# Turning the gathered rows for the next expert: four 128x128 transposes, or sixteen 64x64 products with the identity

## The chip, the cores and the metric

One NeuronCore of a Trainium2 chip runs the whole program. The metric is the device time of one execution in microseconds (us), lower is better. The kernel before took 1175.18 us (median of 3 runs, 1174.42 to 1177.99).

## The reference

A transformer block on 512 tokens of width 1024, all in float32: a mixer (stick-breaking attention, an RWKV-7 recurrence, gates and output projections), and then a mixture of experts with 32 experts. The change lies in the second part, whose meaning is this:

```python
def hierarchical_moe(h, w_group, w_router, w_up1, w_up3, w_down):
    ...
    group_sel = jnp.argmax(group_logits, axis=-1)
    ...
    top_p, top_i = lax.top_k(jax.nn.softmax(in_group, axis=-1), TOP_K_IN_GROUP)
    ...
    for e in range(N_EXPERTS):
        hid = jax.nn.silu(t @ w_up1[e]) * (t @ w_up3[e])
        y = y + combine[:, e:e + 1] * (hid @ w_down[e])
```

Each token goes to two of the 32 experts. `t` is the normed and modulated state: `h = rmsnorm(x) * (1 + sc2) + sh2`.

## The kernel before

The kernel is written by hand, one program for each engine, with semaphores between them; nothing reorders it. Its last stage works through the experts in blocks of up to 64 tokens (`CAP = 64`). There are 30 blocks in a loop over three sets of buffers, and two more behind the loop. More blocks than that would be run only if an expert had more than 64 tokens.

TensorE (the code under `@block.tensor`) does this for each block, in this order, while the weights of later experts stream in from memory:

1. `pick_rows` (L1877): gathers the tokens of the *next* block out of `x1` with a product. The stationary operand is `pick_w[:, t, :]` (128 tokens x 64 slots), the moving operand is 512 of the 1024 columns of `x1`, in four steps over the tokens. It is done for two halves `hf` of the columns; half 0 lands in the PSUM partitions 0 to 63, half 1 in 64 to 127, so the two use different column halves of the array. In float32 each product is two instructions in the trace.
2. `turn_hidden` (L1917): two transposes of the hidden activations of the *current* block.
3. `turn_rows` (L1887): turns the gathered rows so that the model dimension lies on the partitions. It waits for `picked_out`, that is for ScalarE's copy of the picked rows from PSUM to `picked` in SBUF (L868). It then raises `hg_done`.
4. `expert_down` (L1923): the down projection of the current block (L1930).
5. `expert_up` (L1905): the up projection of the next block (L1913). It waits for `hg_ready`, raised by VectorE after eight instructions (L1314) that scale and shift the turned rows into `hgT`.

The column index of the model dimension is read as `8*q + k`: partition `q` of `hgT[:, k, :]` holds column `8*q + k`. Before the change half 0 gathers the columns with `k` = 0 to 3 and half 1 those with `k` = 4 to 7 (runs of 4 neighbours out of every 8), so that one transpose of `picked[:, i::4]`, 128 rows by 128 columns, gives two of the eight planes.

Ahead of the loop stands the routing. VectorE works out which token goes to which slot and raises `sel_made` with L1295; TensorE meanwhile does `idle_products` (L1851), whose results nobody reads, and then the first `pick_rows` and `turn_rows`.

Other lines that the prediction reads, all on TensorE:

- `mod_columns` (L1421), early in the kernel: products whose stationary operand is a slice of every eighth column, 128 partitions by 64 columns, and whose moving operand is one column of ones. A `mod_columns(j)` is eight such products into one column half of the array; `j` alternates the half. L1429 are transposes of a slice of every eighth column, 128x128.
- the chunked recurrence: products of 64x64 operands in the quadrants of the array, stationary operand stored without gaps. L1655 and L1638 use only the two quadrants on the diagonal (partitions `a` to outputs `a`, for `a` = 0 and 64), L1679 and L1691 all four, in turn.

L1412 (`mod_rows`) and L1603 (`attention_output`) are large products that stand next to them.

Of the kernel before, what the change touches and what calls it, by code (L numbers as in the profile page):

```python
# [16 lines left out]
ALU = mybir.AluOpType  # L17
# [3 lines left out]
P = 128  # L21
T = 512
D = 1024
KD = D // P
# [10 lines left out]
CAP = 64  # L35
# [82 lines left out]
def build(nc, x, c, w_mod, b_mod, gains, w_in, gate_bias, shift_mu, w0, w_decay_up, a0, w_iclr_up, w_gate_up,  # L118
# [3 lines left out]
    with ctx:  # L122
# [39 lines left out]
        ps = ctx.enter_context(nc.psum_tensor("ps", [P, 8, 512], F32))  # L162
        psf = ps[:, :, :].rearrange("p b n -> p (b n)")

        def K(name):
            a, w = CONST[name]
            return cst[:, a:a + w]

        def V(name, i=None, n=1):
            a, w = PAR[name]  # L170
            return par[:, a:a + w] if i is None else par[:, a + i:a + i + n]

        def S(i, n=1):
            return arena[:, i:i + n, :].rearrange("p a b -> p (a b)")

        def S4(i):
            return arena[:, i, :].rearrange("p (f t) -> p f t", f=FT)
# [29 lines left out]
        x1 = S(s_x1, 2).rearrange("p (t n) -> p t n", t=NT)  # L207
# [19 lines left out]
        pick_w = S(14, 1)[:, 1536:1792].rearrange("p (t s) -> p t s", t=NT)  # L227
        picked = S(13, 1)[:, 1024:1536]
        hgT = S(12, 1)[:, 0:512].rearrange("p (k s) -> p k s", k=KD)
# [77 lines left out]
        UP_BANK, DOWN_BANK = (2, 3, 6), (4, 5, 7)  # L307
# [617 lines left out]
        def _(dve):  # L925
            links = [0]

            def link(ins):
# [4 lines left out]
            TT, TS, STT, CP = (nc.vector.tensor_tensor, nc.vector.tensor_scalar, nc.vector.scalar_tensor_tensor,  # L933
                               nc.vector.tensor_copy)
# [191 lines left out]
            for n in range(5 * FT):  # L1126
                k, f = n // FT + 1, n % FT
# [182 lines left out]
            def rows_turned_in(count):  # L1310
                dve.wait_ge(hg_done, count)
                for k in range(KD):
                    at = P * (k % 4) + CAP * (k // 4)
                    last = TS(hgT[:, k, :], ps[:, 0, at:at + CAP], V("A1", k), V("SH1", k), ALU.mult, ALU.add)  # L1314
                last.then_inc(hg_ready, 1)

            def pick_of_block(steps_before):
# [5 lines left out]
                TT(pick_w, slot_tmp[:, 0:NT, :], slot_tmp[:, NT:N2, :], ALU.add).then_inc(sel_made, 1)  # L1323

            rows_turned_in(1)
            dve.wait_ge(idx_done, 1)
            where = rt[:, 360:360 + MAXB]
# [34 lines left out]
            with dve.Fori(0, steps) as it:  # L1362
                for u in range(NSET):
                    expert_dve(u, it)
                    rows_turned_in(NSET * it + (u + 2))
                    TS(block_no[:, :], block_no[:, :], 1.0, None, ALU.add).then_inc(sel_step, 1)
                    pick_of_block(2 * NSET * it + (2 * u + 3))
            expert_dve(0, steps)
            rows_turned_in(NSET * steps + 2)
            expert_dve(1, steps)  # L1370

# [27 lines left out]
        def _(pe):  # L1399
            mm, tr = nc.tensor.matmul, nc.tensor.transpose  # L1400
            ident = K("ident")
# [76 lines left out]
            for n, (_, _, m_) in enumerate(proj_tiles):  # L1478
                b = group()
                pe.wait_ge(w_split, n + 1)  # L1480
                for k in range(KD):
# [6 lines left out]
                    last = mm(ps[0:m_, b, :], lo, h_hi[:, k, :], start=False, stop=(k == KD - 1))  # L1488
# [44 lines left out]
            for n in range(3 * NCH):  # L1533
# [5 lines left out]
                for f in range(FT):  # L1539
                    last = tr(ps[0:64, n % 6, P * f:P * f + P], S4(src)[:, f, C * cc:C * cc + C], ident)  # L1540
# [93 lines left out]
            for f in range(FT):  # L1634
# [18 lines left out]
                for cc in range(NCH):  # L1653
                    for a in (0, HD):
                        last = mm(ps[a:a + HD, 4 + f % 2, C * cc:C * cc + C], AR[a:a + HD, f, cc, 0, :],  # L1655
                                  chk[s_B][a:a + HD, f, cc, :], start=True, stop=True, skip_group_check=True)
# [9 lines left out]
            def other_half(f, cc, a):  # L1666
                return a if (f + cc) % 2 == 0 else HD - a
# [55 lines left out]
            for k in range(KD):  # L1723
                last = mm(ps[:, 3, P:P + NG + E], K("ones"), shift_wr[:, k, :], start=(k == 0), stop=(k == KD - 1),
                          skip_group_check=True)
            last.then_inc(modc_turned, 1)

            for cc in range(NCH):
                at = 256 * (cc % 4 // 2)
                for f in range(FT):  # L1730
                    bank = HP_BANK[2 * (cc // 4) + (f + cc) % 2]
                    for a in (0, HD):
                        q = other_half(f, cc, a)
                        last = mm(ps[q:q + HD, bank, at + HD * f:at + HD * f + HD], chk[s_Mak][a:a + HD, f, cc, :],
                                  tok[s_Vt][a:a + HD, cc, f, :], start=True, stop=True, skip_group_check=True)
# [3 lines left out]
            for cc in range(NCH):  # L1739
# [8 lines left out]
                if cc:  # L1748
                    pe.wait_ge(st_evac, cc)
                    for f, a in fa:  # L1750
                        o = other_half(f, cc, a)
                        last = mm(ps[o:o + HD, 4 + f % 2, HD * (f // 2):HD * (f // 2) + HD], AR[a:a + HD, f, cc, 0, :],
                                  cur[a:a + HD, HD * f:HD * f + HD], start=True, stop=True, skip_group_check=True)
# [3 lines left out]
                for f, a in fa:  # L1757
                    i = other_half(f, cc, a)
                    last = mm(ps[a:a + HD, 4 + f % 2, 256 + HD * (f // 2):256 + HD * (f // 2) + HD], chk[s_XT][i:i + HD, f, cc, :],
                              Zs[i:i + HD, HD * f:HD * f + HD], start=True, stop=True, skip_group_check=True)  # L1760
# [10 lines left out]
                for f in range(FT):  # L1771
                    for step in range(3):
                        for a in (0, HD):
                            if step < 2 and cc < NCH - 1:
                                turn, rows_, cols = (tok[s_Bt], sa, slice(HD * f, HD * f + HD)) if step == 0 else (
                                    tok[s_Kt], tok[s_Vt][:, cc, f, :], slice(0, HD))
                                last = mm(ps[a:a + HD, 6, HD * f:HD * f + HD], turn[a:a + HD, cc, f, :], rows_[a:a + HD, cols],
                                          start=(step == 0), stop=(step == 1), skip_group_check=True)
                                if (f, step, a) == (FT - 1, 1, HD):
                                    last.then_inc(st_done, 1)  # L1780
                            if step > 0 or cc:
# [3 lines left out]
                                last = mm(ps[HD - a:2 * HD - a, yb, HD * f:HD * f + HD], turn[a:a + HD], moved[a:a + HD],  # L1785
                                          start=(step == (0 if cc else 1)), stop=(step == 2), skip_group_check=True)
# [18 lines left out]
            for f in range(KD):  # L1805
# [4 lines left out]
                for k in range(FT):  # L1810
                    last = mm(ps[:, f % 4, :], orw[k // 2][:, k % 2, P * f:P * f + P], S4(s_y)[:, k, :], start=(k == 0), stop=(k == FT - 1))  # L1811
# [24 lines left out]
            for t in range(NT):  # L1836
                w = chunk("WO1", KD)
                for k in range(KD):
                    last = mm(ps[:, t, :], merged[:, k, P * t:P * t + P], w[:, k, :], start=(k == 0), stop=(k == KD - 1))  # L1839
                last.then_inc(y_done, 1)  # L1840
            arrived(pe, "WO0")
            for t in range(NT):
                w = chunk("WO0", KD)
                for k in range(KD):
# [4 lines left out]
                    last = mm(ps[:, 4 + t, :], merged[:, k, P * t:P * t + P], w[:, k, :], start=(k == 0), stop=(k == KD - 1))  # L1849
                last.then_inc(y_done, 1)  # L1850
            def idle_products(count):  # L1851

                for _ in range(count):
                    mm(ps[:, 1, :], K("ones"), cst[:, 0:512], start=True, stop=True, skip_group_check=True)
# [9 lines left out]
            def ranks(t0):  # L1864

                pe.wait_ge(oh_ready, t0 // 2 + 1)
                mm(ps[:, 4, E * t0:E * (t0 + 2)], K("before"), oh[:, t0:t0 + 2, :], start=(t0 == 0), stop=False, skip_group_check=True)
                for q in (t0, t0 + 1):
                    last = mm(ps[:, 4, E * (q + 1):E * (NT + 1)].rearrange("p (t e) -> p t e", e=E), K("ones"),
                              oh[:, q:q + 1, :].broadcast_to((P, NT - q, E)), start=False, stop=(q == NT - 1), skip_group_check=True)  # L1870
                return last

            ranks(0)
            ranks(2).then_inc(rank_done, 1)
            idle_products(7)

            def pick_rows(u, count):  # L1877

                pe.wait_ge(sel_made, count)
                for t in range(NT):  # L1880
                    for hf in range(2):
                        cols = x1[:, t, :].rearrange("p (q k) -> p q k", k=KD)[:, :, 4 * hf:4 * hf + 4]
                        last = mm(ps[64 * hf:64 * hf + 64, UP_BANK[u], :].rearrange("p (q k) -> p q k", k=4), pick_w[:, t, :], cols,  # L1883
                                  start=(t == 0), stop=(t == NT - 1))
                last.then_inc(pick_done, 1)

            def turn_rows(count):  # L1887

                pe.wait_ge(picked_out, count)
                pe.sem_inc(register_pass, 1)  # L1890
                for i in range(4):
                    last = tr(ps[:, 0, P * i:P * i + P], picked[:, i::4], ident)  # L1892
                last.then_inc(hg_done, 1)

            pick_rows(0, 1)
            turn_rows(1)
            for ch in range(2):
                for t in range(NT):
                    pe.wait_ge(sel_ready, NT * ch + t + 1)
                    for hf in range(2):  # L1900
                        last = mm(ps[64 * hf:64 * hf + 64, 3, 0:MAXB], slot_hot[:, NT * ch + t, :], selb[:, ch, t, :],
                                  start=(ch == 0 and t == 0), stop=(ch == 1 and t == NT - 1))
# [34 lines left out]
            with pe.Fori(0, steps) as it:  # L1937
                for u in range(NSET):
# [3 lines left out]
                    expert_down(u, it)  # L1942
                    expert_up((u + 1) % NSET, it + (1 if u + 1 == NSET else 0))
            pick_rows(1, NSET * steps + 2)
            turn_hidden(0, steps)
            turn_rows(NSET * steps + 2)
            pe.wait_ge(sel_ready, 2 * NT + 1)
            for hf in range(2):
                for t in range(NT):
                    last = mm(ps[64 * hf:64 * hf + 64, 7, P * t:P * t + P], selw[:, t, :], ident, start=True, stop=True,  # L1950
                              skip_group_check=True)
# [53 lines left out]
```

## Time and profile before

| | |
|---|---|
| median of 3 runs | 1175.18 us (1174.42 to 1177.99) |
| the profiled execution | 1177.99 us, span 1176.2 us |
| TensorE (PE) busy | 1113.3 us, 95% of the span |
| VectorE (DVE) / ScalarE (ACT) / GpSimd busy | 427.7 / 274.8 / 131.0 us |
| expert blocks | 32, of which 30 in the loop |
| mean granted TensorE clock | 0.987 |

The profile lists, for each instruction, its engine, the line of the kernel, what it writes and reads, when it started and what the engine had waited for. The time outside the span (1177.99 less 1176.2) lies around the first and the last instruction. PEld are weight loads, the loading of the stationary operand, which can run beside products. Starts of matmuls are measured and their ends are modelled, so the length of a piece of TensorE's work is best taken from its start to the start of what follows.

### The profile page before, as it was taken

The numbers are of one execution on the slowest core, as the hardware profiler recorded it, in microseconds if no ns is written. First come the engines' busy times: TensorE is split into PE (matmuls) and PEld (weight loads), VectorE is DVE, ScalarE is ACT, GpSimd is POOL, SyncE is SP. The second block draws the span as 40 slices with busy tenths as digits, with TensorE's granted clock in tenths as the row PEclk, the third lists the DMA queues.
The fourth block names the chain that finished last, engine by engine and source line by source line (L and its number), as shares of the span: only waits on it lengthen the run. The fifth ranks groups of instructions, "written<-read, shape, count | busy, mean of one in ns | idle before, by whom it ended". The sixth has DMA issues, their size and how long they took to land.

```text
span 1176.2 us, 17424 instructions
## 1 busy us (share of the span) xinstructions
PE 1113.3 (95%) x7294; PEld 539.2 (46%) x7294; DVE 427.7 (36%) x909; ACT 274.8 (23%) x435; POOL 131.0 (11%) x161
## 2 busy tenths in 40 slices
PE   3899999999998999999999899999999999999996
PEld 1578644466555676454446333333333333333342
DVE  1322566465447442114214722222222222222224
ACT  2342350075552222123023011011110110010114
POOL 0345200003320100000000000000000000000002
PEclk9699999999999999999999999999999999999999
DMA  9434303443321002316332899999999999999915
GB/s 326 150 130 139 129 15 143 143 143 108 108 92 52 3 4 75 109 57 228 142 147 104 330 385 414 422 421 420 415 411 422 419 407 417 420 416 407 424 52 219
DMA packets 68049, 275.36 MB, mean 234 GB/s; under 512 B 8154, under 2 KB 17644, under 8 KB 43418
## 3 DMA queue, kind: packets, MB, share of 16 engines
q1 hardware_dynamic: 63408, 265.94, 57.3%
q10 hardware_dynamic: 2026, 4.42, 1.0%
q0 software_dynamic: 2560, 4.20, 0.9%
q8 instruction: 43, 0.70, 0.3%
q14 instruction: 12, 0.10, 0.0%
HBM read 268.23 MB, written 10.50 MB: 237 GB/s over the span
## 4 chain that ended last, share of the span: by engine, by line
PE 85%; ACT 5%; DVE 5%; DMA 2%; issue 1%; POOL 1%; SPq 0%; ACTq 0%; DVEq 0%
PE ps L1913 19%; PE ps L1930 10%; PE ps L1883 9%; PE ps L1592 7%; PE ps L1473 5%; PE ps L1603 2%; PE ps L1486 2%; PE ps L1487 2%; PE ps L1488 2%; PE ps L1839 2%; PE ps L1849 2%; PE ps L1811 2%; PE ps L1518 2%; PE ps L1892 2%; DMA ring<-in_w_mod 2%; ACT arena L868 2%
## 5 line engine op out<-in xcount | busy, mean ns | idle before, releaser
L1913 PE MATMUL ps<-arena 128*64 128x512 f32 x672 | 148.1, 592 | 0.0
L1592 PE MATMUL ps<-arena,ring 128*128 128x512 f32 x256 | 118.6, 604 | 0.0
L1883 PE MATMUL ps<-arena 128*64 128x512 f32 x512 | 115.3, 592 | 1.4 <-DVE arena L1295 1.4
L1358 DVE TENSOR_TENSOR arena<-arena,ps 128x256 f32<-128x256 f32 x32 | 13.5, 421 | 235.2 <-ACT arena L877 235.2
L1913 PEld LDWEIGHTS ps<-arena 128*64 128x64 f32 x672 | 48.9, 137 | 95.4 <-issue 95.4
L1913 PE MATMUL ps<-ring,arena 128*64 128x512 f32 x352 | 77.4, 593 | 1.2 <-DVE arena L1314 1.2
L1930 PE MATMUL ps<-arena 128*64 128x512 f32 x336 | 76.7, 599 | 0.5 <-DVE arena L1360 0.5
L1314 DVE TENSOR_SCALAR arena<-ps,par 128x64 f32<-128x64 f32 x256 | 67.4, 335 | 22.6 <-PE ps L1892 22.6
L1883 PEld LDWEIGHTS ps<-arena 128*64 128x64 f32 x512 | 36.6, 137 | 74.8 <-issue 72.6
L1592 PEld LDWEIGHTS ps<-arena,ring 128*128 128x128 f32 x256 | 46.1, 190 | 48.8 <-issue 47.2
L877 ACT ACTIVATE arena<-ps 128x256 f32<-128x256 f32 x32 | 12.3, 383 | 203.5 <-PE ps L1913 203.5
L1473 PE MATMUL ps<-arena,ring 128*128 128x512 f32 x128 | 55.1, 592 | 0.0
L531 POOL TENSOR_SCALAR_AFFINE_SELECT arena<-arena 128x128 f32<-128x128 f32 x64 | 32.3, 538 | 186.4 <-DVE arena L1070 168.6
L1486 PE MATMUL ps<-h_upper,w_parts 128*128 128x512 f32 (+1 forms) x120 | 47.9, 399 | 4.4 <-ACT arena L642 4.4
L884 ACT ACTIVATE arena<-ps 128x512 f32<-128x512 f32 x32 | 19.1, 597 | 140.6 <-PE ps L1930 140.6
L1913 PEld LDWEIGHTS ps<-ring,arena 128*64 128x64 f32 x352 | 25.1, 137 | 51.1 <-issue 49.7
L1360 DVE COPY arena<-ps 128x256 f32<-128x256 f32 x32 | 13.6, 424 | 94.4 <-PE ps L1920 94.4
L515 POOL TENSOR_TENSOR w_parts<-ring,w_parts 128x1024 fp32r<-128x1024 f32 (+1 forms) x15 | 38.6, 2576 | 81.4 <-ACT w_parts L634 81.4
L1487 PE MATMUL ps<-h_lower,w_parts 128*128 128x512 f32 (+1 forms) x120 | 47.5, 396 | 0.0
L1488 PE MATMUL ps<-h_upper,w_parts 128*128 128x512 f32 (+1 forms) x120 | 47.5, 396 | 0.0
L566 POOL COPY dst_now<-dst_i 128x1 int32 x27 | 5.0, 183 | 361.1 <-ACT arena L884 361.1
L868 ACT ACTIVATE arena<-ps 128x512 f32<-128x512 f32 x32 | 19.1, 597 | 105.0 <-PE ps L1883 105.0
(361 smaller groups left out, 1552.8 us busy)
## 6 DMA issues: line engine op xcount, KB each, us to landing
arena<-in_w_up SPq DMA_DIRECT2D x84, 1024.0 KB, 10.4
ring<-in_w_up SPq DMA_DIRECT2D x44, 1024.0 KB, 10.2
ring<-in_w_down SPq DMA_DIRECT2D x11, 2048.0 KB, 9.6
arena<-in_w_down SPq DMA_DIRECT2D x11, 2048.0 KB, 9.5
ring<-in_w_mod SPq DMA_DIRECT2D x10, 2048.0 KB, 9.2
arena<-in_w_down SPq DMA_DIRECT2D x20, 1024.0 KB, 8.7
ring<-in_w_in SPq DMA_DIRECT2D x6, 2048.0 KB, 8.4
ring<-in_w_in SPq DMA_DIRECT2D x8, 1024.0 KB, 8.9
```

The source lines that it names most:

```text
L515: nc.gpsimd.tensor_tensor(w_parts[:, n % 2, 1, :, 0:w], chunk(name, KD)[:, :, a:a + w], w_parts[:, n % 2, 0, :, 0:w].bitcast(F32), ALU.sub ...
L531: last = nc.gpsimd.affine_select(out=v, in_=v, compare_op=ALU.is_gt, fill=0.0, base=0, pattern=[[1, P]], channel_multiplier=-1)
L868: A(picked, ps[:, UP_BANK[u], :], ACT.Copy).then_inc(picked_out, 1)
L1314: last = TS(hgT[:, k, :], ps[:, 0, at:at + CAP], V("A1", k), V("SH1", k), ALU.mult, ALU.add)
L1473: last = mm(ps[0:m_, b, :], w[:, k, a:a + m_], hT[:, k, :], start=(k == 0), stop=(k == KD - 1))
L1486: mm(ps[0:m_, b, :], hi, h_hi[:, k, :], start=(k == 0), stop=False)
L1487: mm(ps[0:m_, b, :], hi, h_lo[:, k, :], start=False, stop=False)
L1488: last = mm(ps[0:m_, b, :], lo, h_hi[:, k, :], start=False, stop=(k == KD - 1))
L1592: last = mm(ps[:, bank, :], w[:, k, P * (n % 2):P * (n % 2) + P], hT[:, k, :], start=(k == 0), stop=(k == KD - 1))
L1883: last = mm(ps[64 * hf:64 * hf + 64, UP_BANK[u], :].rearrange("p (q k) -> p q k", k=4), pick_w[:, t, :], cols, start=(t == 0), stop=(t == ...
L1913: last = mm(ps[64 * hf:64 * hf + 64, UP_BANK[u], :].rearrange("p (m n) -> p m n", m=2), hgT[:, k, :], up_pair(u, k)[:, :, 256 * hf:256 * h ...
L1930: last = mm(ps[64 * hf:64 * hf + 64, DOWN_BANK[u], :], hv2[:, k % 2, k // 2, :], wd[:, k % 2, 512 * hf:512 * hf + 512], start=(k == 0), st ...
```

## The change

`pick_rows` gathers neighbouring columns: half 0 the columns 0 to 511, half 1 the columns 512 to 1023. `picked` then holds partitions `q` = 0 to 63 of every plane `k` in its upper 64 rows, and `q` = 64 to 127 in its lower 64 rows. `turn_rows` is done in sixteen ordinary products instead of four transposes: for each of the eight planes and each half, 64 rows by every eighth column (64 of them) is the stationary operand, and a 64x64 piece of the identity the moving one; each writes its own quarter in the same PSUM bank. VectorE reads the planes in the order in which they now lie. And of the idle products behind the ranks, three are left of seven.

```diff
             def rows_turned_in(count):
                 dve.wait_ge(hg_done, count)
                 for k in range(KD):
-                    at = P * (k % 4) + CAP * (k // 4)
-                    last = TS(hgT[:, k, :], ps[:, 0, at:at + CAP], V("A1", k), V("SH1", k), ALU.mult, ALU.add)
+                    last = TS(hgT[:, k, :], ps[:, 0, CAP * k:CAP * k + CAP], V("A1", k), V("SH1", k), ALU.mult, ALU.add)
                 last.then_inc(hg_ready, 1)
...
-            idle_products(7)
+            idle_products(3)
...
                 for t in range(NT):
                     for hf in range(2):
-                        cols = x1[:, t, :].rearrange("p (q k) -> p q k", k=KD)[:, :, 4 * hf:4 * hf + 4]
-                        last = mm(ps[64 * hf:64 * hf + 64, UP_BANK[u], :].rearrange("p (q k) -> p q k", k=4), pick_w[:, t, :], cols,
+                        last = mm(ps[64 * hf:64 * hf + 64, UP_BANK[u], :], pick_w[:, t, :], x1[:, t, 512 * hf:512 * hf + 512],
                                   start=(t == 0), stop=(t == NT - 1))
...
-                for i in range(4):
-                    last = tr(ps[:, 0, P * i:P * i + P], picked[:, i::4], ident)
+                for k in range(KD):
+                    for a in (0, CAP):
+                        last = mm(ps[a:a + CAP, 0, CAP * k:CAP * k + CAP], picked[a:a + CAP, k::KD], ident[a:a + CAP, a:a + CAP],
+                                  start=True, stop=True, skip_group_check=True)
                 last.then_inc(hg_done, 1)
```

## Rows read from the trace of the kernel before

**Rows 1.** The page: the chain that ended last, by engine.
```profile
PE 85%; ACT 5%; DVE 5%; DMA 2%; issue 1%; POOL 1%; SPq 0%; ACTq 0%; DVEq 0%
```

**Rows 2.** Timeline of one block in the loop: start us, us, engine, line.
```profile
703.36 3.60 PE L1883 MATMUL ps<-arena 128*64 128x512 f32 x16
...
707.01 0.60 ACT L868 ACTIVATE arena<-ps 128x512 f32<-128x512 f32 x1 [3.05 <-PE ps L1883]
...
707.75 0.72 PE L1892 MATMUL ps<-cst,arena 128*128 128x128 f32 x4 [0.35 <-ACT arena L868]
708.40 3.65 PE L1930 MATMUL ps<-arena 128*64 128x512 f32 x16
708.51 2.10 DVE L1314 TENSOR_SCALAR arena<-ps,par 128x64 f32<-128x64 f32 x8 [0.64 <-PE ps L1892]
...
711.88 7.04 PE L1913 MATMUL ps<-ring,arena 128*64 128x512 f32 x32
...
718.75 3.60 PE L1883 MATMUL ps<-arena 128*64 128x512 f32 x16
```

**Rows 3.** Waits of the stage from 660 to 1145 us: us in total, times, longest.
```profile
PE ps L1892 <- ACT arena L868: 11.7, 32, 0.8
...
PE ps L1913 <- DVE arena L1314: 1.2, 1, 1.2
```

**Rows 4.** Stages: length, then busy us of each engine, granted clock, DMA share, GB/s.
```profile
655.00:659.00 4.00, 2.63 (x9) 0.89 (x9) 3.71 (x15) 0.00 (x0) 0.00 (x0) 1.00 1.02 424
...
672.58:1137.00 464.42, 453.88 (x2116) 162.10 (x2114) 126.09 (x391) 47.71 (x91) 34.91 (x60) 1.00 0.97 400
```

**Rows 5.** Groups by line and shape, whole kernel: busy us, mean ns, idle before.
```profile
L1892 PE MATMUL ps<-cst,arena 128*128 128x128 f32 x128 | 22.9, 302 | 11.7 <-ACT arena L868 11.7
...
L1883 PEld LDWEIGHTS ps<-arena 128*64 128x64 f32 x512 | 36.6, 137 | 74.8 <-issue 72.6 <-DVE arena L1295 2.2
...
L1829 PEld LDWEIGHTS ps<-wr,arena 128*128 128x128 f32 x64 | 7.7, 192 | 2.1 <-issue 1.4 <-ACT arena L851 0.7
...
L1421 PEld LDWEIGHTS ps<-cst,arena 128*64 128x64 f32 x64 | 7.5, 216 | 3.1 <-issue 3.0
```

**Rows 6.** Timeline of TensorE early in the kernel: slices of every eighth column.
```profile
31.98 3.55 PE L1421 MATMUL ps<-cst,arena 128*64 128x1 f32 x32
35.46 3.45 PE L1412 MATMUL ps<-arena,rt 128*32 128x512 f32 x16
38.84 2.08 PE L1421 MATMUL ps<-cst,arena 128*64 128x1 f32 x16
40.85 0.71 PE L1429 MATMUL ps<-cst,arena 128*128 128x128 f32 x4
```

**Rows 7.** Timeline of TensorE in the recurrence: 64x64 operands without gaps.
```profile
388.13 1.10 PE L1655 MATMUL ps<-arena 64*64 64x64 f32 x32
389.06 1.92 PE L1638 MATMUL ps<-arena 64*64 64x128 f32 x32
...
396.00 0.69 PE L1679 MATMUL ps<-arena 64*64 64x64 f32 x32
396.62 1.13 PE L1603 MATMUL ps<-arena,ring 128*128 128x512 f32 x2
...
442.52 0.69 PE L1691 MATMUL ps<-arena 64*64 64x64 f32 x32
443.04 1.04 PE L1702 MATMUL ps<-arena 64*64 64x64 f32 x30
```

**Rows 8.** Timeline of TensorE around the idle products.
```profile
650.60 6.26 PE L1854 MATMUL ps<-cst 128*128 128x512 f32 x14
658.23 3.65 PE L1883 MATMUL ps<-arena 128*64 128x512 f32 x16 [1.37 <-DVE arena L1295]
```

**Rows 9.** Timeline of TensorE: work behind an idle stretch in the recurrence.
```profile
371.86 2.54 PE L1638 MATMUL ps<-arena 64*64 64x128 f32 x32 [3.25 <-DVE arena L1118]
```

**Rows 10.** Stages, columns as in rows 4.
```profile
374.00:376.00 2.00, 2.00 (x38) 2.00 (x36) 1.37 (x3) 0.00 (x0) 0.00 (x0) 0.50 0.00 0
...
35.46:38.84 3.38, 3.38 (x17) 0.59 (x16) 0.00 (x0) 0.00 (x0) 0.00 (x0) 0.54 1.05 382
```

## The prediction

> **What bounds the kernel now.** I read the chain that ended last first: TensorE holds 85% of it [rows 1]. In the stage with the expert blocks it is busy for 453.88 of 464.42 us at the full clock [rows 4]. The timeline of one block shows why. A block takes 718.75 - 703.36 = 15.39 us, and TensorE goes from the gathering (L1883) over two transposes of the hidden rows, the turning (L1892) and the down projection (L1930) to the up projection (L1913) with one gap, of 0.35 us, in which it waits for ScalarE's copy of the picked rows [rows 2]. The list of waits says the same for all blocks: 32 waits for that copy, 11.7 us in total, and a single wait of L1913 for VectorE, in the first block [rows 3]. No wait of TensorE for a transfer is there. The weights arrive at 400 GB/s over the stage, where a stretch just before it reached 424 [rows 4], so memory has some 6% in hand: it isn't the bound, and a slower TensorE only makes it wait more. So whatever is added between the copy and the down projection lengthens every block by as much.
>
> **The turning, before.** Four transposes, one record each (128 records, 32 turns) [rows 5]. From their start to the start of the down projection pass 708.40 - 707.75 = 0.65 us [rows 2].
>
> **The turning, after.** Sixteen products, and every float32 product is two records, each with its own weight load (as in L1883, 8 products and 16 records): 32 loads and 32 matmuls. No row has the form exactly (64x64 in the two diagonal quadrants, stationary operand of every eighth column), but each of its properties has one.
>
> First, 64x64 products on the diagonal with a stationary operand without gaps: 32 records of L1655 take 389.06 - 388.13 = 0.93 us, when more such work follows. With all four quadrants in use 32 records of L1691 take 443.04 - 442.52 = 0.52 us. Going from 64x64 work to full-array work costs about 0.10 us: 32 records of L1679 take 396.62 - 396.00 = 0.62 us with large products behind them, against those 0.52 [rows 7]. The way into the new form costs nothing, since TensorE then waits for the copy anyway, 0.35 us with nothing in flight [rows 2].
>
> Second, a stationary operand of every eighth column. L1421 loads 128x64 of it, and its loads last 216 ns on average, where loads of the same 64 columns without gaps (L1883) last 137 ns, and 128 columns without gaps 192 ns (L1829) [rows 5]. So 64 spread columns load more slowly than 128 neighbouring ones. The pace says it too: 16 records of L1421, with a moving operand of one column that costs almost nothing, take 40.85 - 38.84 = 2.01 us, 0.126 us each; 32 records that change the column half once take 35.46 - 31.98 = 3.48 us, 0.109 us each [rows 6]. The saving at that change, 4.02 - 3.48 = 0.54 us, is a sign that loads for two different parts of the array can go side by side; the gap-free loads surely do, with 32 of them in 0.52 us [rows 7].
>
> The new turn alternates between two quadrants, sixteen records in each. If each quadrant is bound by its spread loads at 0.126 us, and the two go side by side, the turn takes 16 x 0.126 = 2.01 us, and with the step back to the full array 2.11. From the first load to the first matmul I add 0.06, an estimate from nothing better than the small start-up inside those same groups (between zero and 0.1), which gives 2.17. That is 2.17 - 0.65 = 1.52 us more for each turn. There are 32 turns, and each is on the path: 30 in the loop, the first (where L1913 even waits for the turned rows) and the last. 32 x 1.52 = 48.6 us.
>
> The two ends. Without any penalty for the spread columns it is the pace of L1655: 0.93 + 0.10 = 1.03, which is 0.38 more, 12 us in all. With the loads of both quadrants one after the other it is 32 x 0.126 + 0.16 = 4.18, 3.53 more, 113 us in all. At 0.109 a load and side by side it is 1.74 + 0.16 = 1.90, 1.25 more, 40 us in all. I take 0.126 because it is the pace of consecutive loads into one and the same place, and side by side because that is what every quadrant row shows.
>
> Here a rule of the Trainium skill gives another result. "TensorE: Matmul & The Clock Gate", section "LDWEIGHTS (loading the stationary operand)", has the load time depend on the number of columns alone, columns over 1.2 in ns, so 53 ns for 64. By it the spread columns cost nothing extra, and the sum would be the 12 us of the low end. The trace agrees for operands without gaps (192 against 137 ns is 55 ns for 64 more columns), but its spread loads are 79 ns longer, which is why I don't take it.
>
> **What stands behind the turn.** VectorE's eight instructions start with the end of the turn and take 2.10 us; TensorE has the down projection of 711.88 - 708.40 = 3.48 us in between [rows 2], so both slide together and that cover, about 1.2 us, stays. VectorE's own instructions read 64 neighbouring columns of PSUM before and after: nothing. ScalarE's and GpSimd's work of a block has 15 us to fit into: nothing. No DMA and no queue is moved.
>
> **The gathering.** Its moving operand changes from runs of four columns to 512 neighbouring ones. Its 16 records take 3.60 us, the 32 of the up projection, which reads neighbouring columns, 7.04, the same for each [rows 2]. There is nothing in it to gain. If I am wrong, it is less than the difference of those two, 0.08 us a block.
>
> **The idle products.** Four fewer, of two records each: 14 records take the 6.26 us from 650.60, 0.45 us a record, and 8 x 0.45 = 3.6 us of useless work goes. The gathering behind them starts when VectorE is ready, and TensorE had been idle for 1.37 us by then [rows 8], so it starts no earlier: the gain is nothing. The idle stretch becomes 1.37 + 3.6 = 5.0 us. Behind an idle stretch of 3.25 us (L1638, at 371.86) [rows 9] the granted clock was at 0.50, the level of 1.2 GHz, two microseconds into the work [rows 10]. I expect the same here for the first gathering. One stretch of lowered clock cost 3.38 x (1 - 0.54) = 1.55 us [rows 10]; the bounds are nothing (if the low clock falls into the idle time) and twice that. I take 1.5.
>
> **The sum.** 48.6 + 1.5 = 50 us. The durations are of an execution of 1177.99 us, 1.8 more than its span, which gives 1228; that execution was the slowest of three, 2.8 over the median, and an added amount of engine time doesn't depend on it, so I set the forecast on the median: 1175.2 + 50 = 1225 us.
>
> **The rivals.**
>
> 1. *Spread columns load as fast as neighbouring ones* (what the rule of the Trainium skill above also says). Then the slow pace of L1421 would come from its own shape, loads and one-column products in a single place taking turns. For it: the gap-free diagonal rows. Against it: the load records themselves are longer, 216 against 137 ns. 12 + 1.5 us: 1189.
> 2. *The loads don't go side by side*, since both quadrants read the same slow way. For it: no row with spread loads in two quadrants in turn. Against it: the 0.54 us saved at the change of half. 113 + 1.5 us: 1290.
> 3. *The clock falls inside the loop.* The block then has a thin stretch, two small transposes, the wait and 2.1 us of small products, and the clock fell behind thin work before: after the 3.48 us of L1421, in which TensorE never stopped, the following 3.38 us had 0.54 [rows 6, 10]. Against it: the new products are far denser than one column, and the stretch is shorter. Priced at 1.55 us a fall on top of the forecast: in every fourth block 12 us, 1237; in every block 50 us, 1275.
> 4. *The other side: no slower.* The sixteen products run at the four-quadrant pace of L1691, as the array has room for them: 0.52 + 0.10 = 0.62 us against 0.65. Then nothing is lost, 1174 to 1177. It decides if the pace of a record is below 0.019 us, ((0.65 + 0.11) - 0.16) / 32. Against it: only two quadrants are used, and the rows with two take 0.93 [rows 7].
>
> **How the numbers follow.** The forecast with its own range 1214 to 1232 (loads of 0.109 to 0.13 us, side by side) has 0.55; rival 1 with 0.15; rival 2 with 0.12; rival 3 with 0.10; rival 4 with 0.03; and 0.05 for what I don't see. A range from 1186 to 1262 takes in the forecast, rival 1 and most of rival 3, about 0.79. Left out are one-after-another loads and no change. This kernel's runs tell about 0.3% (3.5 us) from nothing. Faster than that: 0.02, a part of what I don't see. Within it: 0.04, rival 4 above all. Slower: 0.94.
>
> **What would show it.** In the profile after, the turn should have 32 records a block on L1892's successor, with 2.1 to 2.2 us from its start to the start of the down projection, its loads lasting over 200 ns; a block of 16.9 us; the wait for ScalarE's copy still 0.35 us; records of the gathering at an unchanged 0.215 us; a granted clock at 1.00 through the loop and at 0.5 for some microseconds at the first gathering; VectorE's wait before the up projection absent except in the first block. It would be wrong if the loads last 137 ns (rival 1), if the turn takes over 4 us (rival 2), or if the clock row of the loop is below 1.00 (rival 3).

## The result, and the profile after

The changed kernel takes 1223.26 us (median of 3 runs, 1223.1 to 1223.58), where the kernel before took 1175.18: a ratio of 1.0404, 95% interval 1.0377 to 1.0431. That is 48.1 us more, against a forecast of 50 (1225 us). The profiled execution took 1223.02 us with a span of 1221.2 us.

The chain that ended last is TensorE's as before [rows 1]:

```profile
PE 83%; ACT 5%; DVE 5%; DMA 4%; issue 1%; POOL 1%; SPq 0%; ACTq 0%; DVEq 0%; POOLq 0%
```

The timeline of one block in the loop after the change (start us, us, engine, line; L1881 is the gathering, L1891 the turning):

```profile
689.44 3.60 PE L1881 MATMUL ps<-arena 128*64 128x512 f32 x16
...
693.80 2.03 PEld L1891 LDWEIGHTS ps<-cst,arena 64*64 64x64 f32 x32 [0.52 <-issue]
693.83 2.14 PE L1891 MATMUL ps<-cst,arena 64*64 64x64 f32 x32 [0.35 <-ACT arena L868]
695.90 3.65 PE L1930 MATMUL ps<-arena 128*64 128x512 f32 x16
696.00 2.11 DVE L1313 TENSOR_SCALAR arena<-ps,par 128x64 f32<-128x64 f32 x8 [2.07 <-PE ps L1891]
...
699.38 7.04 PE L1913 MATMUL ps<-arena 128*64 128x512 f32 x32
...
706.25 3.60 PE L1881 MATMUL ps<-arena 128*64 128x512 f32 x16
```

Beside [rows 2] everything has its old length but the turn: 695.90 - 693.83 = 2.07 us from its start to the start of the down projection, where it was 0.65. A block takes 706.25 - 689.44 = 16.81 us in place of 15.39, the same 1.42 more. The gap ahead of the turn is still 0.35 us, and the gathering still hands over after 3.5 us.

The groups of the whole kernel (busy us, mean ns, idle before) give the count and the cause, to be read beside [rows 5]:

```profile
L1891 PE MATMUL ps<-cst,arena 64*64 64x64 f32 x1024 | 68.4, 282 | 11.7 <-ACT arena L868 11.7
...
L1891 PEld LDWEIGHTS ps<-cst,arena 64*64 64x64 f32 x1024 | 64.9, 212 | 17.5 <-issue 17.5
```

1024 records are 32 turns of 32. A load of 64 spread columns lasts 212 ns, as the 216 ns of L1421 promised, and not the 137 ns of neighbouring ones.

The timeline of TensorE at the first gathering, to be read beside [rows 8]:

```profile
646.93 2.82 PE L1853 MATMUL ps<-cst 128*128 128x512 f32 x6
654.55 5.95 PE L1881 MATMUL ps<-arena 128*64 128x512 f32 x16 [4.80 <-DVE arena L1295]
661.30 2.14 PE L1891 MATMUL ps<-cst,arena 64*64 64x64 f32 x32 [0.79 <-ACT arena L868]
```

And the stages (length, busy us of each engine, granted clock, DMA share, GB/s):

```profile
655.00:658.00 3.00, 3.00 (x8) 0.71 (x6) 2.12 (x13) 0.00 (x0) 0.00 (x0) 0.50 1.01 421
658.00:659.00 1.00, 1.00 (x6) 0.36 (x4) 0.00 (x0) 0.00 (x0) 0.00 (x0) 0.50 1.05 434
659.00:660.00 1.00, 1.00 (x8) 0.25 (x4) 0.00 (x0) 0.00 (x0) 0.00 (x0) 0.89 0.96 401
...
690.00:900.00 210.00, 205.44 (x1238) 86.23 (x1236) 53.36 (x168) 19.59 (x38) 14.02 (x24) 1.00 0.96 385
```

The idle stretch is 4.80 us, the clock is at 0.50 (1.2 GHz) behind it until 659 us, and the gathering takes 5.95 us where it took 3.65. In the loop the clock is at 1.00.

The sum from the two traces: 32 x 1.42 = 45.4 us, and 5.95 - 3.65 = 2.3 us, together 47.7. The medians differ by 48.1. The spans of the two profiled executions differ by only 1221.2 - 1176.2 = 45.0 us, because the one before had reached its first gathering 3.7 us later (658.23 against 654.55). From there to the end they differ by 48.7, and the 0.9 us beyond the sum comes after the start of the last up projection, where no work was changed; no run shows whether it comes of the change.

### The profile page after: what moved, and what is told of

Read it like the earlier page. It is cut to its first block, busy times and chain, and to the rows that moved or that the text cites. A ratio compares the mean times of both kernels' runs of the same rounds, so it can differ in the third digit from the quotient of the medians.

```text
span 1221.2 us, 19200 instructions
## 1 busy us (share of the span) xinstructions
PE 1153.1 (94%) x8182; PEld 582.5 (48%) x8182; DVE 428.5 (35%) x909; ACT 274.9 (23%) x435; POOL 131.3 (11%) x161
## 4 chain that ended last, share of the span: by engine, by line
PE 83%; ACT 5%; DVE 5%; DMA 4%; issue 1%; POOL 1%; SPq 0%; ACTq 0%; DVEq 0%; POOLq 0%
PE ps L1913 17%; PE ps L1881 9%; PE ps L1930 9%; PE ps L1591 6%; PE ps L1891 6%; PE ps L1472 4%; PE ps L1485 2%; PE ps L1602 2%; PE ps L1486 2%; PE ps L1487 2%; PE ps L1838 2%; PE ps L1848 2%; PE ps L1810 2%; PE ps L1517 2%; DMA ring<-in_w_mod 2%; ACT arena L868 2%
## 5 line engine op out<-in xcount | busy, mean ns | idle before, releaser
L1881 PE MATMUL ps<-arena 128*64 128x512 f32 x512 | 117.6, 602 | 4.8 <-DVE arena L1295 4.8
L1891 PE MATMUL ps<-cst,arena 64*64 64x64 f32 x1024 | 68.4, 282 | 11.7 <-ACT arena L868 11.7
L1881 PEld LDWEIGHTS ps<-arena 128*64 128x64 f32 x512 | 37.3, 139 | 79.9 <-issue 74.3
L1891 PEld LDWEIGHTS ps<-cst,arena 64*64 64x64 f32 x1024 | 64.9, 212 | 17.5 <-issue 17.5
L884 ACT ACTIVATE arena<-ps 128x512 f32<-128x512 f32 x32 | 19.1, 597 | 183.2 <-PE ps L1930 183.2
L1486 PE MATMUL ps<-h_lower,w_parts 128*128 128x512 f32 (+1 forms) x120 | 47.7, 398 | 0.0
```

What stands on the lines that cost most here:

```text
L1486: mm(ps[0:m_, b, :], hi, h_lo[:, k, :], start=False, stop=False)
L1881: last = mm(ps[64 * hf:64 * hf + 64, UP_BANK[u], :], pick_w[:, t, :], x1[:, t, 512 * hf:512 * hf + 512], start=(t == 0), stop=(t == NT - 1))
L1891: last = mm(ps[a:a + CAP, 0, CAP * k:CAP * k + CAP], picked[a:a + CAP, k::KD], ident[a:a + CAP, a:a + CAP], start=True, stop=True, skip_gr ...
```

## The experiments

All ratios are against the kernel before, run on the same chip. The changed kernel's 1223.26 us stands for comparison.

### Spread columns or the form: neighbouring columns for the sixteen products

```diff
-                A(picked, ps[:, UP_BANK[u], :], ACT.Copy).then_inc(picked_out, 1)
+                A(picked.rearrange("p (k q) -> p q k", k=KD), ps[:, UP_BANK[u], :].rearrange("p (q k) -> p q k", k=KD), ACT.Copy).then_inc(picked_out, 1)
...
-                        last = mm(ps[a:a + CAP, 0, CAP * k:CAP * k + CAP], picked[a:a + CAP, k::KD], ident[a:a + CAP, a:a + CAP],
+                        last = mm(ps[a:a + CAP, 0, CAP * k:CAP * k + CAP], picked[a:a + CAP, CAP * k:CAP * k + CAP], ident[a:a + CAP, a:a + CAP],
```

> The changed kernel, but ScalarE's copy stores the picked rows plane by plane, so that each of the sixteen stationary operands is 64 neighbouring columns. Theory (the turn is bound by loading spread columns): load records fall from 213 to about 137 ns, the turn from 2.07 to about 1.03 us, 32 x 1.04 = 33 us less than the changed kernel, about 1190 us. Rival (the form itself, 64x64 products on two quadrants with small moving operands, costs it): the turn stays at 2.07 us, 1223 us. ScalarE's copy writes with gaps now; should it take longer than 0.60 us, each 0.1 us adds 3 us.

Measured: 1206.56 us, ratio 1.0261 (1.0239 to 1.0283). Timeline of one block of it:

```profile
709.55 1.04 ACT L868 ACTIVATE arena<-ps 128x512 f32<-128x512 f32 x1 [3.05 <-PE ps L1881]
...
710.73 1.15 PE L1891 MATMUL ps<-cst,arena 64*64 64x64 f32 x32 [0.80 <-ACT arena L868]
711.81 3.65 PE L1930 MATMUL ps<-arena 128*64 128x512 f32 x16
```

Its group of loads (busy us, mean ns, idle before):

```profile
L1891 PEld LDWEIGHTS ps<-cst,arena 64*64 64x64 f32 x1024 | 33.3, 135 | 31.9 <-issue 31.9
```

The same sixteen products, in the same quadrants and the same number, take 711.81 - 710.73 = 1.08 us when their columns are neighbours, and their loads last 135 ns. So the form costs 1.08 - 0.65 = 0.43 us a turn, and the spread columns the other 0.99. Why spread columns load more slowly, no run here shows. The copy that writes with gaps takes 1.04 us instead of 0.60 and gives back 0.44 us of it, which is why the whole is 1206.6 and not 1190.

Then the same with the gaps on the other side of the copy. The first one walked through PSUM without gaps and wrote SBUF in steps of 64 columns; this one reads PSUM in steps of eight and writes without gaps:

```diff
-                A(picked.rearrange("p (k q) -> p q k", k=KD), ps[:, UP_BANK[u], :].rearrange("p (q k) -> p q k", k=KD), ACT.Copy)
+                A(picked.rearrange("p (k q) -> p k q", k=KD), ps[:, UP_BANK[u], :].rearrange("p (q k) -> p k q", k=KD), ACT.Copy)
```

> As the first experiment (picked rows stored plane by plane, sixteen products), but ScalarE's copy walks through PSUM with gaps and writes SBUF without. Theory: the turn is 1.07 us as there, and the copy takes about 0.60 us if it was the writing with gaps that made it 1.04 us there: 32 x 0.44 = 14 us less than there, about 1192 us. Rival (any gap, read or written, slows the copy): 1.04 us again, 1206 us.

Measured: 1191.38 us, ratio 1.0144 (1.0128 to 1.0159). The copy is back at 0.60 us and the turn takes 709.59 - 708.51 = 1.08 us:

```profile
707.77 0.60 ACT L868 ACTIVATE arena<-ps 128x512 f32<-128x512 f32 x1 [3.05 <-PE ps L1881]
708.51 1.15 PE L1891 MATMUL ps<-cst,arena 64*64 64x64 f32 x32 [0.35 <-ACT arena L868]
709.59 2.79 PE L1930 MATMUL ps<-arena 128*64 128x512 f32 x12
```

This kernel does exactly the arithmetic of the changed one, 31.9 us faster, and 32 x 0.99 = 31.7. The spread columns alone are two thirds of the loss of 48.1.

### How far apart must the columns be

Every second and every fourth column; what is turned are then other columns than the reference wants.

```diff
-                        last = mm(ps[a:a + CAP, 0, CAP * k:CAP * k + CAP], picked[a:a + CAP, k::KD], ident[a:a + CAP, a:a + CAP],
+                        last = mm(ps[a:a + CAP, 0, CAP * k:CAP * k + CAP], picked[a:a + CAP, 128 * (k // 2) + k % 2:128 * (k // 2) + 128:2], ident[a:a + CAP, a:a + CAP],
```

> The changed kernel with every second column, not every eighth, as stationary operand of the sixteen products (other columns of the picked rows are turned, so the result is not the reference's). Theory (a load is slow as soon as its columns aren't neighbours): loads of about 213 ns, a turn of 2.07 us, 1223 us. Rival (it is the distance of 32 bytes that costs, in proportion): loads nearer to 137 ns, a turn between 1.1 and 1.4 us, 1192 to 1202 us.

Measured: 1191.78 us, ratio 1.0146 (1.0130 to 1.0161), so my theory that any gap costs it was wrong. For every fourth column the slice is `256 * (k // 4) + k % 4:256 * (k // 4) + 256:4`.

> The changed kernel with every fourth column, not every eighth, as stationary operand of the sixteen products (other columns are turned, so the result is not the reference's). Every second column loaded as fast as neighbouring ones, every eighth at 213 ns. If the step lies between two and four columns: loads of about 213 ns, a turn of 2.07 us, 1223 us. If it lies between four and eight: 135 ns, 1.1 us, 1192 us. Anything in proportion to the distance would be near 160 ns and 1.4 us, 1201 us.

Measured: 1222.62 us, ratio 1.0406 (1.0391 to 1.0422). The load groups of the two kernels, second column first:

```profile
L1891 PEld LDWEIGHTS ps<-cst,arena 64*64 64x64 f32 x1024 | 34.2, 135 | 17.5 <-issue 17.5
```

```profile
L1891 PEld LDWEIGHTS ps<-cst,arena 64*64 64x64 f32 x1024 | 64.8, 212 | 17.5 <-issue 17.5
```

It is a step, not a slope: distances of one and two float32 load in 135 ns, of four and eight in 212. Three, five and so on weren't tried.

### Side by side, or one after the other

```diff
-                for k in range(KD):
-                    for a in (0, CAP):
+                for a in (0, CAP):
+                    for k in range(KD):
```

> The changed kernel with its sixteen products in another order: all eight of the first quadrant, then all eight of the second. Theory (loads for different quadrants go side by side only because they alternate): sixteen records in a row in one quadrant at 0.126 us, twice, so a turn of about 4.1 us, 65 us more, 1288 us. Rival (loads don't depend on the quadrant, or are pulled far ahead): the turn stays near 2.07 us, 1223 us.

Measured: 1302.25 us, ratio 1.1084 (1.1059 to 1.1108). The timeline of one block:

```profile
696.52 3.60 PE L1891 MATMUL ps<-cst,arena 64*64 64x64 f32 x32 [0.35 <-ACT arena L868]
700.05 5.31 PE L1930 MATMUL ps<-arena 128*64 128x512 f32 x16
...
705.19 7.03 PE L1913 MATMUL ps<-arena 128*64 128x512 f32 x32
```

And the stage (length, busy us of each engine, granted clock, DMA share, GB/s):

```profile
690.00:1130.00 440.00, 431.88 (x2228) 194.72 (x2226) 96.31 (x299) 35.73 (x68) 25.61 (x44) 0.94 0.83 333
```

The same products, grouped by quadrant, take 700.05 - 696.52 = 3.53 us where alternating ones take 2.07. So loads for two quadrants do go side by side, and only if neighbours in the program are for different ones. I had expected 4.1. At the single change of quadrant the two do overlap in the trace: the last load of the first quadrant starts at 698.27 us, but the first of the second already at 697.99, where one step of 0.12 behind the last would be 698.39. That is 0.40 us of the missing 0.57, and was a saving of 0.54 us in [rows 6]; most of the rest is the pace, 0.120 us a load in place of 0.126 (32 x 0.006 = 0.19). "TensorEngine Tiling (Array Packing)" of the Trainium skill, section "Key Properties", says that different tiles can load and multiply in parallel; this pair of runs agrees.

The run is also slower than its turn explains: 32 x 1.46 = 47 us of 79. The other 32 us are what rival 3 of the prediction described: the mean clock of the stage is 0.94, and in the block above the down projection takes 705.19 - 700.05 = 5.14 us instead of 3.48, behind 3.5 us of small products. The clock is at 0.50 as it starts:

```profile
696.50:700.05 3.55, 3.53 (x33) 3.48 (x33) 0.13 (x1) 0.00 (x0) 0.00 (x0) 0.99 1.00 425
700.05:702.00 1.95, 1.95 (x7) 0.72 (x8) 1.84 (x8) 0.00 (x0) 0.00 (x0) 0.50 0.99 420
```

It isn't so in every block. In 20 of them, two out of every three, the down projection takes 4.95 to 5.18 us, in the others 3.48, as behind this turn:

```profile
736.42 3.60 PE L1891 MATMUL ps<-cst,arena 64*64 64x64 f32 x32 [0.36 <-ACT arena L868]
739.94 3.65 PE L1930 MATMUL ps<-ring,arena 128*64 128x512 f32 x16
```

Added up over the 20 blocks, the excess over 3.48 is 32.1 us, all that the turns leave unexplained. With a turn of 2.07 us the clock stays at 1.00 through the loop, and every down projection takes 3.48.

The other direction, four quadrants in turn; the turned halves of the odd planes are exchanged in the result. A first form with all planes in one bank gave no result. In this one the odd planes go to a second bank, and VectorE reads them from there (the diff shows TensorE's part):

```diff
                 for k in range(KD):
                     for a in (0, CAP):
-                        last = mm(ps[a:a + CAP, 0, CAP * k:CAP * k + CAP], picked[a:a + CAP, k::KD], ident[a:a + CAP, a:a + CAP],
+                        o = a if k % 2 == 0 else CAP - a
+                        last = mm(ps[o:o + CAP, UP_BANK[u] if k % 2 else 0, CAP * k:CAP * k + CAP], picked[a:a + CAP, k::KD], ident[a:a + CAP, a:a + CAP],
```

> The changed kernel, but the products of every odd plane write the other 64 output partitions, into the free bank of the picked rows, so that all four quadrants of the array are used in turn; the turned halves of those planes are exchanged in the result. If each quadrant has its own load path: eight records in each at 0.126 us, a turn of about 1.15 us, 29 us less than the changed kernel, 1194 us. If the limit is the reading of 64 rows with gaps, whichever quadrant it is for: the turn stays at 2.07 us, 1223 us.

Measured: 1193.71 us, ratio 1.0160 (1.0144 to 1.0175). The timeline of one turn:

```profile
709.44 1.21 PE L1892 MATMUL ps<-cst,arena 64*64 64x64 f32 x32 [0.35 <-ACT arena L868]
710.58 1.94 PE L1931 MATMUL ps<-arena 128*64 128x512 f32 x8
```

The group of its loads:

```profile
L1892 PEld LDWEIGHTS ps<-cst,arena 64*64 64x64 f32 x1024 | 35.1, 213 | 17.8 <-issue 17.8
```

Each load still lasts 213 ns, but the turn takes 710.58 - 709.44 = 1.14 us. A quadrant's own loads are the limit, not the reading of 64 rows. The second bank isn't what helps: the thirty-two records with neighbouring columns all wrote one bank and took 1.08 us.

### The idle products

The changed kernel with seven again:

```diff
-            idle_products(3)
+            idle_products(7)
```

> The changed kernel with seven idle products again. Theory (the idle stretch ahead of the first gathering lowers the clock): the idle stretch is 1.3 us, the first gathering takes 3.6 us again in place of 5.95, about 2.3 us less, 1221 us. Rival (the lowered clock costs nothing in the end): no difference, 1223 us.

Measured: 1220.96 us (1219.39 to 1223.68), ratio 1.0382 (1.0362 to 1.0402). The median is 2.3 us lower, as expected; the single times overlap with the changed kernel's, and the timeline decides:

```profile
656.99 3.65 PE L1881 MATMUL ps<-arena 128*64 128x512 f32 x16 [1.37 <-DVE arena L1295]
```

And the kernel before with three:

```diff
-            idle_products(7)
+            idle_products(3)
```

> The kernel before with three idle products in place of seven, nothing else. Theory: the idle stretch ahead of the first gathering is about 4.9 us, the granted clock falls, the first gathering takes about 5.95 in place of 3.65 us, 2.3 us more in all, 1177 us. Rival (what the products cost and what the clock costs cancel, or the clock falls into the wait): no difference.

Measured: 1177.18 us, ratio 1.0016 (1.0006 to 1.0025), a small loss whose interval just leaves out 1. The gathering has 4.81 us of idle time ahead and takes 6.45 us:

```profile
655.08 6.45 PE L1883 MATMUL ps<-arena 128*64 128x512 f32 x16 [4.81 <-DVE arena L1295]
```

I had expected 5.95. The clock came back later here, and when it does varies: in the eight profiled kernels with three idle products the first gathering took 5.91 to 6.58 us, with runs of four columns or with neighbouring ones, and in all five with seven idle products 3.65. The price of the idle stretch is thus 2.3 to 2.9 us, and 2.3 stands near its low end.

### The gathering alone

The kernel before with this edit; the transposes stay, so the planes hold other columns.

```diff
-                        cols = x1[:, t, :].rearrange("p (q k) -> p q k", k=KD)[:, :, 4 * hf:4 * hf + 4]
-                        last = mm(ps[64 * hf:64 * hf + 64, UP_BANK[u], :].rearrange("p (q k) -> p q k", k=4), pick_w[:, t, :], cols,
+                        cols = x1[:, t, 512 * hf:512 * hf + 512]
+                        last = mm(ps[64 * hf:64 * hf + 64, UP_BANK[u], :], pick_w[:, t, :], cols,
```

> The kernel before with the gathering of neighbouring columns alone; the four transposes stay as they are, so the turned planes hold other columns than the reference wants. Theory: the runs of four columns cost nothing, 16 records in 3.60 us either way, 1175 us. Rival (the gathering gains up to 0.08 us a block): 1172 us.

Measured: 1176.43 us, ratio 1.0005 (0.9995 to 1.0014), and the same 3.60 us for its sixteen records:

```profile
670.55 3.60 PE L1883 MATMUL ps<-arena 128*64 128x512 f32 x16
```

Runs of four columns as a moving operand cost nothing here.

### Two kernels that are faster than both

What the first experiments taught, applied to the kernel before: its transposes also read spread columns (every fourth, `picked[:, i::4]`), and a copy can remove the gaps at no cost if it reads them from PSUM.

```diff
-                A(picked, ps[:, UP_BANK[u], :], ACT.Copy).then_inc(picked_out, 1)
+                A(picked.rearrange("p (i c) -> p i c", i=4), ps[:, UP_BANK[u], :].rearrange("p (c i) -> p i c", i=4), ACT.Copy).then_inc(picked_out, 1)
...
-                    last = tr(ps[:, 0, P * i:P * i + P], picked[:, i::4], ident)
+                    last = tr(ps[:, 0, P * i:P * i + P], picked[:, P * i:P * i + P], ident)
```

> The kernel before with its four transposes, of which each now takes 128 neighbouring columns, since ScalarE's copy reads PSUM with gaps and stores plane by plane. Theory: the transposes' loads fall from 208 to about 141 ns and their spacing from 0.12 to 0.11 us, so the turn goes from 0.65 to about 0.58 us: 2 us less, 1173 us, if the copy stays at 0.60 us. If the copy takes 1.04 us: 32 x 0.44 - 2 = 12 us more, 1187 us.

Measured: 1172.02 us, ratio 0.9976 (0.9967 to 0.9986). The turn takes 706.45 - 705.89 = 0.56 us in the timeline:

```profile
705.03 0.51 PE L1920 MATMUL ps<-cst,arena 128*128 128x128 f32 x2
705.15 0.60 ACT L868 ACTIVATE arena<-ps 128x512 f32<-128x512 f32 x1 [3.05 <-PE ps L1883]
...
705.89 0.63 PE L1892 MATMUL ps<-cst,arena 128*128 128x128 f32 x4 [0.35 <-ACT arena L868]
706.45 3.65 PE L1930 MATMUL ps<-arena 128*64 128x512 f32 x16
```

The group of its loads, 208 ns in the kernel before, and that of `turn_hidden`, which still reads every second column:

```profile
L1892 PEld LDWEIGHTS ps<-cst,arena 128*128 128x128 f32 x128 | 13.4, 140 | 17.5 <-issue 17.5
...
L1920 PEld LDWEIGHTS ps<-cst,arena 128*128 128x128 f32 x64 | 10.1, 206 | 27.0 <-issue 25.1 <-DVE arena L1358 1.8
```

With neighbouring columns on both sides, the sixteen products take 1.08 us a turn and the four transposes 0.56, so the form itself costs 0.52.

What was left was the 0.35 us of waiting for the copy, so the copy is made in two halves:

```diff
+                for h in range(2):
+                    A(picked[:, 256 * h:256 * h + 256].rearrange("p (i c) -> p i c", i=2),
+                      ps[:, UP_BANK[u], :].rearrange("p (c i) -> p i c", i=4)[:, 2 * h:2 * h + 2, :], ACT.Copy).then_inc(picked_out, 1)
...
-                pe.wait_ge(picked_out, count)
+                pe.wait_ge(picked_out, 2 * count - 1)
...
+                    if i == 2:
+                        pe.wait_ge(picked_out, 2 * count)
```

> As the kernel before with neighbouring columns for its four transposes (1172.0 us), but ScalarE's copy is made in two halves of two planes each, and the first two transposes wait for the first half alone. Two copies of 256 columns at 0.38 us each end 0.16 us later than one of 0.60 us, but only two transposes then come behind them: the down projection starts about 0.07 to 0.1 us earlier in each block, 2 to 3 us less, about 1169.5 us. Rival (the second copy comes late enough to eat it, or the extra wait costs as much): no difference, or up to 3 us more.

Measured: 1164.7 us, ratio 0.9914 (0.9900 to 0.9927), a gain of 10.5 us where I had expected about 6. The timeline of one block:

```profile
702.84 0.51 PE L1924 MATMUL ps<-cst,arena 128*128 128x128 f32 x2
702.95 0.66 ACT L869 ACTIVATE arena<-ps 128x256 f32<-128x256 f32 x2 [3.05 <-PE ps L1885]
...
703.48 0.63 PE L1896 MATMUL ps<-cst,arena 128*128 128x128 f32 x4
704.04 3.65 PE L1934 MATMUL ps<-arena 128*64 128x512 f32 x16
```

I had priced the second copy at 0.38 us behind the first. Each of the two does last 0.38, but they overlap: together they take 0.66, 0.06 more than one copy of all 512 columns, so the second half is there before the third transpose wants it. From the hidden rows' transposes to the down projection it is 704.04 - 702.84 = 1.20 us, where the kernel with one copy has 706.45 - 705.03 = 1.42, 0.22 more in each of 32 blocks, 7 us.

## Why the prediction was right

- **What bounds the kernel.** Right: the block grew by exactly what the turn grew, 1.42 us, and no new wait of TensorE came in the expert blocks.
- **The turn.** Right in its mechanism, and the term was 0.10 us too large: 2.07 us, not 2.17, so 45.4 us and not 48.6. The mis-sized part is the pace of 0.126 us. I had it from 16 records in 2.01 us of L1421, but that time held their own start-up and the step to the work behind them, which I then added once more. In the trace after, thirteen steps between loads of one quadrant (694.02 to 695.58 us) take 1.56 us, 0.120 each, and L1421's loads start 0.120 apart too (39.06 to 40.62 us). Sixteen of these make 1.92 us, and the start-up and the step back add the 0.15 that is left of the 2.07; I had put 0.16. That most of the added time comes from the spread columns and not from the form is shown (1.08 us against 2.07 for the same products in the same order), and so is the side-by-side loading (3.53 us when grouped, 1.14 over four quadrants).
- **The low end.** The 0.38 us more for neighbouring columns was 0.43 when measured.
- **The rule weighed against the row.** "TensorE: Matmul & The Clock Gate" of the Trainium skill, section "LDWEIGHTS (loading the stationary operand)", has the load depend on the number of columns alone. For 64 columns one or two apart the runs agree that the distance doesn't matter (135 ns either way), and with neighbouring columns the loads of one quadrant start 0.058 us apart (710.81 to 711.57 us, thirteen steps), near the 53 ns. For four and eight apart, 212 ns and 0.120 us apart, the measurement decides against it. Rival 1 is wrong here, but my own sentence that spread columns load more slowly was too wide as well: for a product it holds from a distance somewhere above two.
- **The idle products.** The mechanism was right (idle stretch, clock at 0.50, nothing gained in the start), the size too small: 2.3 us by the trace, not 1.5, and up to 2.9 in other kernels. I had taken the price of a stretch of 3.38 us, and here the low clock lasted longer, from 654.55 to beyond 659 us.
- **The gathering.** Right: no change in its 3.5 us, and alone no measurable difference.
- **The rivals.** Loads one after the other, no difference, and the clock inside the loop didn't come. The last one was near, though: with a turn 1.5 us longer the clock fell in two blocks out of three.

The two sizes erred in opposite directions, which makes the total (50 against 48.1) look a little better than its parts.

## What to carry to other kernels

Look at how the stationary operand's columns lie before counting products: here float32 columns four or more apart took 212 ns a load instead of 135, and with small moving operands the load is the whole price. Where an engine copies from PSUM anyway, let that copy remove the gaps, if it does so at no cost (here by reading PSUM in steps). Order small products so that neighbours in the program go to different parts of the array, and remember that a wait for one long copy may shrink by cutting the copy in two.

## What the runs showed of the hardware that I had not expected

- The load time of 64 float32 columns in a product is a step in the distance: 135 ns at one and two, 212 ns at four and eight. The load of a transpose was slow already at every second column (`turn_hidden`, 206 ns for 128 columns, against 140 when neighbouring).
- ScalarE's copy of 128x512 float32 from PSUM took 1.04 us when it wrote SBUF in steps of 64 columns, and 0.60 us when it read PSUM in steps of eight; whether the side or the step matters wasn't told apart.
- Two ScalarE copies of 256 columns in a row took 0.66 us together, though one lasts 0.38.
- Behind a turn of 3.53 us of small products the down projection was slowed in two blocks out of three (4.95 to 5.18 us, with the granted clock at 0.50 in the block shown) and not in the third (3.48 us), though TensorE's only idle time in the loop was 0.35 us a block.
